# Decoder step: expert results combined in the router's five blocks of 104 tokens, combine weights kept in SBUF

## The chip, the cores and the metric

One NeuronCore of a Trainium2 chip runs the whole program. The metric is device time of one execution in microseconds (us). The five engines have instruction streams of their own and meet at semaphores: TensorE (PE, with its weight loads as PEld), VectorE (DVE), ScalarE (ACT), GpSimd (POOL) and SyncE (SP), which only issues transfers. Transfers run on 16 DMA engines that all the queues share. In the profile q1 is SP's queue, q10 is ACT's, q0 is POOL's.

## The reference

The kernel computes one inference step of a decoder with two layers for 512 prompt tokens and 8 sample tokens, 520 in all, with a model width of 1024. Each layer is a mixer, then a mixture of 16 experts, then a gated embedding. The change lies in the second of these:

```python
def hier_moe(x, w_rg, b_rg, w_re, b_re, w_gate, w_up, w_down):
    ...
    w_sel = jax.nn.softmax(e_val, axis=-1) * p_group
    expert_id = g_idx * EXPERTS_PER_GROUP + e_idx
    combine = jnp.sum(jax.nn.one_hot(expert_id, N_EXPERTS, dtype=jnp.float32) * w_sel[..., None], axis=1).astype(x.dtype)
    y = jnp.zeros_like(xf)
    for e in range(N_EXPERTS):
        hid = jax.nn.silu(xf @ w_gate[e]) * (xf @ w_up[e])
        y = y + combine[:, e:e + 1] * (hid @ w_down[e])
    return y.reshape(shp)
```

Every token has two experts, so there are 1040 expert rows of 1024 numbers, and two combine weights per token.

## The kernel before

The program is written by hand, engine by engine, with every wait in the code. One layer goes through these stages:

- **Router.** The tokens stand as five blocks of 104 (RT = 104, NRT = 5), one token per partition. DVE computes the two combine weights of every token into `wts[104, 2, 5]` (lines 1725 and 1726) long before the experts are through. ACT writes the normalised tokens to `x_rows` in DRAM, five transfers of 104 rows each (line 1143).
- **Expert loop.** For each of the 16 experts SP loads three weight units of 2 MB (gate, up, down) into a ring of six (line 601). ACT copies each half unit into a rounded high part (line 1162), DVE subtracts to get the low part (line 1748), PE multiplies with both (lines 2377 to 2379). SP may issue the next unit into a slot when PE has used its last half. POOL gathers each expert's tokens from `x_rows` (line 819), three experts ahead, and scatters its result rows to `y_rows` in DRAM (line 824).
- **The combine weights' detour.** The combine stage takes tokens in other blocks than the router: four of 128 and one of 8. So POOL, behind the scatter of expert 4, writes `wts` to `w_rows` in DRAM (line 853, two transfers), and behind the scatter of expert 6 reads it back as `w128` and `w8` (lines 859 and 861, three transfers). Ahead of the write it loads the rows of the embedding, `p_tok` and `p_smp` (lines 849 and 851).
- **Combine.** When all the rows have been scattered, SP loads them: the 8 sample tokens first into `y8` (line 648), then per 128-token block two transfers of 512 KB into the ring slots `y0` and `y1` (line 651). For each block ACT multiplies the first expert's rows by their weight (lines 1252 and 1255), DVE multiplies the second's and adds (lines 1832 and 1835, `weigh_second`), PE turns the block into channel order by eight transposes (line 2020, called by `turn_rows`), and DVE adds it to the residual `hT` (line 1864, `add_block`). The blocks come in the order 4 (the samples), 0, 1, 2, 3. PE's projections of the embedding (`pvalue`, line 2065, eight of them) and DVE's copies of their results (line 1870) are interleaved with the blocks by hand.
- **Gate.** The next products (lines 2531 to 2533) need all the blocks added.

The address of `y8` in the shared arena is also used by temporary tiles of earlier and later stages. Tokens stand on partitions in these tiles, so a weighing is 1024 elements long for a block of 8 tokens as for one of 128.

Of the kernel before, what the change touches and what calls it, by code (L numbers as in the profile page):

```python
# [162 lines left out]
def decoder_step(nc, a, out):  # L163

    with ExitStack() as ctx:
# [16 lines left out]
        w_rows = [nc.dram_tensor(f"w_rows{i}", (2, T), F32, kind="Internal").ap() for i in range(2)]  # L182
# [32 lines left out]
        w128 = sb("w128", [P, 2, 4])  # L215
        w8 = sb("w8", [TS, 2])
# [139 lines left out]
        y8 = shaped(arena[0:TS, ar.at:ar.at + 2 * D], (2, D))  # L356
# [70 lines left out]
        s_wrow, s_wload = sem("s_wrow"), sem("s_wload")  # L427
# [17 lines left out]
        def unit(n):  # L445
            return slots[SLOT[n]][0][:]
# [104 lines left out]
        def _(sp):  # L551
# [34 lines left out]
            for layer in range(2):  # L586
# [61 lines left out]
                sp.dma_start(y8, y_rows[layer].rearrange("(k t) d -> t k d", k=2)[TP:T]).then_inc(s_yg[4], 16)  # L648
                for i in range(4):
                    for k in range(2):  # L650
                        sp.dma_start(unit(UNIT[("y", layer, k)])[:, i * D:(i + 1) * D],
                                     y_rows[layer][k * T + i * P:k * T + (i + 1) * P, :]).then_inc(s_yg[i], 16)
# [12 lines left out]
        def _(pool):  # L665
# [126 lines left out]
            for layer in range(2):  # L792
# [41 lines left out]
                for e in range(NE):  # L834
                    if e + GATHERS < NE:

                        pool.wait_ge(s_xtf, NE * layer + e + 1)
                        gather(e + GATHERS)
                    if not e:
                        pool.wait_ge(s_tab, routed + 1)  # L840
                    pool.wait_ge(s_y, NE * layer + e + 1)
                    if e >= 2:

                        pool.wait_ge(s_ys[e % 2], 16 * (NE // 2 * layer + e // 2))
                    scatter(e)
                    if e == 4:

                        pool.wait_ge(s_tab, routed + 2)
                        pool.dma_start(p_tok, a["p_prompt"][layer, 0].rearrange("(i p) c -> p i c", p=P)
                                       ).then_inc(s_pin[0], 16)  # L850
                        pool.dma_start(p_smp, a["p_sample"][layer, :, 0, :]).then_inc(s_pin[1], 16)
                        for k in range(2):
                            pool.dma_start(w_rows[layer][k].rearrange("(i r) -> r i", r=RT), wts[:, k, :],
                                           allow_slow_non_contiguous=True).then_inc(s_wrow, 16)
                    if e == 6:

                        pool.wait_ge(s_wrow, 32 * (layer + 1))
# [62 lines left out]
        def _(act):  # L920
# [201 lines left out]
            for layer in range(2):  # L1122
# [126 lines left out]
                act.wait_ge(s_wload, 48 * (layer + 1))  # L1249
                y0 = unit(UNIT[("y", layer, 0)])  # L1250
                act.wait_ge(s_yg[4], 16 * (layer + 1))
                nc.scalar.activation(y8[:, 0, :], y8[:, 0, :], ACT.Copy, scale=w8[:, 0:1]).then_inc(s_ya, 1)
                for i in range(4):
                    act.wait_ge(s_yg[i], 32 * (layer + 1))
                    nc.scalar.activation(y0[:, i * D:(i + 1) * D], y0[:, i * D:(i + 1) * D], ACT.Copy,
                                         scale=w128[:, 0, i:i + 1]).then_inc(s_ya, 1)
# [111 lines left out]
        def _(dve):  # L1368
# [285 lines left out]
            for layer in range(2):  # L1654
# [174 lines left out]
                def weigh_second(i):  # L1829
                    dve.wait_ge(s_ya, NRT * layer + (i + 2 if i < 4 else 1))  # L1830
                    if i < 4:
                        v.scalar_tensor_tensor(y0[:, i * D:(i + 1) * D], y1[:, i * D:(i + 1) * D], w128[:, 1, i:i + 1],
                                               y0[:, i * D:(i + 1) * D], ALU.mult, ALU.add).then_inc(s_yc, 1)
                    else:
                        v.scalar_tensor_tensor(y8[:, 0, :], y8[:, 1, :], w8[:, 1:2], y8[:, 0, :], ALU.mult, ALU.add
                                               ).then_inc(s_yc, 1)
# [22 lines left out]
                def add_block(i):  # L1859

                    s = drain_wait(dve, "combine", (layer, i))
                    n = P if i < 4 else TS
                    h = hT[:, :, i * P:i * P + n]
                    v.tensor_tensor(h, h, s.rearrange("p a b -> p (a b)")[:, 0:KT * n].rearrange("p (k c) -> p k c", c=n),
# [151 lines left out]
        def _(pe):  # L2016
# [303 lines left out]
            for layer in range(2):  # L2320
# [180 lines left out]
                def turn_rows(i):  # L2501
# [4 lines left out]
                    pe.wait_ge(s_yc, NRT * layer + (i + 2 if i < 4 else 1))  # L2506
                    for d in range(KT):
                        if i < 4:
                            ins = tr(s[:, d // 4, (d % 4) * P:(d % 4 + 1) * P], y0[:, i * D + d * P:i * D + (d + 1) * P], P)
                        else:  # L2510
                            ins = tr(s[:, 0, d * TS:(d + 1) * TS], y8[:, 0, d * P:(d + 1) * P], TS)
# [211 lines left out]
```

## Time and profile before

| | |
|---|---|
| time, median of 3 runs | 1351.64 us (1346.49 to 1356.22) |
| the profiled execution's own time | 1350.1 us |
| its span, first to last instruction | 1348.4 us |
| PE busy | 1267.9 us (94%) |
| DVE busy | 1012.1 us (75%) |
| ACT busy | 714.2 us (53%) |
| POOL busy | 249.2 us (18%) |
| DMA queue q1 (SP), share of 16 engines | 51.3% |
| DMA queue q0 (POOL), share of 16 engines | 11.6% |

The profile is of one execution. A table of stretches gives, for each stretch of the span, how long each engine was busy, the granted clock of PE as a part of full speed, the mean busy share of the 16 DMA engines and the rate they moved. A list of waits says how long an engine stood idle and what released it. The chain of waits follows the work that ended last back in time. PE ends the experts' products near 613 us in layer 0 and near 1249 us in layer 1; the combine stages follow, to about 640 and 1276 us.

### The profile page before, as it was taken

To read this page: it belongs to the slowest core of one execution; us is meant where nothing else is said; L and a number is where in the kernel's file an instruction comes from. 1 tells how busy PE (TensorE), PEld (TensorE's weight loads), DVE (VectorE), ACT (ScalarE), POOL (GpSimd) and SP (SyncE) were. 2 spreads that over 40 slices of the span, in tenths; PEclk is the share of its full clock that TensorE was granted. 3 is DMA by queue.
4 is the path that set the end of the run, shared out by engine and by line. 5 is a ranking of instruction groups with operands and counts; after the bars stand their busy time and mean duration, and the time that the engine had idled before them with its cause. 6 is when DMAs were issued, how large, how long until landed. Compare 5 with 4: busy or idle time off the path is not lost.

```text
span 1348.4 us, 16970 instructions
## 1 busy us (share of the span) xinstructions
PE 1267.9 (94%) x6599; PEld 1007.8 (75%) x6600; DVE 1012.1 (75%) x1025; ACT 714.2 (53%) x661; POOL 249.2 (18%) x259
## 2 busy tenths in 40 slices
PE   7999999979999999998999999997999999999897
PEld 5885455967788788776778884597778878887676
DVE  3698656367988888885746999845799888997664
ACT  4001564354688777773740013534577877886464
POOL 2231354001123322210001001100212322220000
PEclk9998999999999999999999999999999999999997
DMA  9879263164899999985460003016599999997301
GB/s 340 307 264 365 95 250 128 64 251 157 315 371 354 323 369 376 369 329 208 150 249 1 1 0 126 8 63 239 189 338 389 360 333 381 394 376 273 147 1 64
DMA packets 121719, 314.13 MB, mean 233 GB/s; under 512 B 9036, under 2 KB 9696, under 8 KB 119584
## 3 DMA queue, kind: packets, MB, share of 16 engines
q1 hardware_dynamic: 105806, 251.94, 51.3%
q0 software_dynamic: 13616, 56.54, 11.6%
q10 hardware_dynamic: 2234, 4.75, 0.9%
q8 instruction: 46, 0.75, 0.2%
q14 instruction: 17, 0.14, 0.0%
HBM read 304.20 MB, written 26.70 MB: 245 GB/s over the span
## 4 chain that ended last, share of the span: by engine, by line
PE 45%; DVE 4%; DMA 2%; ACT 2%; issue 1%; POOLq 0%; SPq 0%; DVEq 0%; PEldq 0%; ACTq 0%
PE ps L2065 9%; PE ps L2377 6%; PE ps L2379 6%; PE ps L2378 6%; PE ps L2300 3%; PE ps L2020 3%; PE ps L2531 2%; PE ps L2532 2%; PE ps L2533 2%; PE ps L2597 2%; DMA ring<-in_w_gate_e 2%; PE ps L2609 1%; PE ps L2028 1%; PE ps L2644 1%; PE ps L2543 1%
## 5 line engine op out<-in xcount | busy, mean ns | idle before, releaser
L2378 PE MATMUL ps<-ring_parts,arena_parts 128*128 128x512 f32 x768 | 299.6, 390 | 0.0
L1748 DVE TENSOR_TENSOR ring_parts<-ring,arena_parts 128x2048 fp32r<-128x2048 f32 x96 | 219.1, 2290 | 36.6 <-ACT arena_parts L1162 35.5
L1748 DVE TENSOR_TENSOR ring_parts<-ring,xnT_parts 128x2048 fp32r<-128x2048 f32 x96 | 218.4, 2289 | 33.2 <-ACT xnT_parts L1162 31.8
L1162 ACT ACTIVATE arena_parts<-ring 128x2048 fp32r<-128x2048 f32 x96 | 182.4, 1915 | 79.4 <-PE ps L2379 41.4
L1162 ACT ACTIVATE xnT_parts<-ring 128x2048 fp32r<-128x2048 f32 x96 | 182.5, 1916 | 73.8 <-PE ps L2379 52.7
L2065 PE MATMUL ps<-xnT,ring 128*128 128x260 f32 x896 | 198.2, 383 | 3.1 <-DVE arena L1433 1.6
L2065 PEld LDWEIGHTS ps<-xnT,ring 128*128 128x128 f32 x896 | 169.7, 190 | 31.0 <-issue 2.7
L2377 PE MATMUL ps<-arena_parts 128*128 128x512 f32 x384 | 154.2, 402 | 13.4 <-DVE arena_parts L1752 5.3
L2378 PEld LDWEIGHTS ps<-ring_parts,arena_parts 128*128 128x128 f32 x768 | 144.8, 189 | 28.9
L2377 PE MATMUL ps<-xnT_parts,arena_parts 128*128 128x512 f32 x384 | 152.9, 398 | 7.0 <-DVE arena_parts L1752 4.5
L2379 PE MATMUL ps<-arena_parts 128*128 128x512 f32 x384 | 150.9, 393 | 0.0
L2379 PE MATMUL ps<-xnT_parts,arena_parts 128*128 128x512 f32 x384 | 149.9, 390 | 0.0
L824 POOL DMA_INDIRECT y_rows<-arena,tab_i x32 | 65.1, 2035 | 457.8 <-ACT arena L1174 418.7
L819 POOL DMA_INDIRECT arena<-x_rows,tab_i x32 | 73.5, 2296 | 136.1 <-issue 69.8
L2020 PE MATMUL ps<-ident,arena 128*128 128x128 f32 (+6 forms) x613 | 84.2, 283 | 15.2 <-DMA arena<-in_x_prompt 7.1
L1927 DVE SCALAR_TENSOR_TENSOR arena<-arena,wdw 128x512 f32<-128x512 f32 x120 | 93.2, 777 | 4.9 <-DVE arena L1953 0.2
L2020 PEld LDWEIGHTS ps<-ident,arena 128*128 128x128 f32 (+6 forms) x613 | 74.3, 146 | 28.3 <-issue 7.7
L2377 PEld LDWEIGHTS ps<-arena_parts 128*128 128x128 f32 x384 | 72.6, 189 | 29.6 <-issue 11.2
L2377 PEld LDWEIGHTS ps<-xnT_parts,arena_parts 128*128 128x128 f32 x384 | 72.1, 188 | 23.9 <-DVE arena_parts L1752 5.5
L2379 PEld LDWEIGHTS ps<-arena_parts 128*128 128x128 f32 x384 | 72.2, 188 | 16.9
L2379 PEld LDWEIGHTS ps<-xnT_parts,arena_parts 128*128 128x128 f32 x384 | 72.1, 188 | 15.7
L2300 PE MATMUL ps<-arena_parts,ring_parts 128*128 128x260 f32 x448 | 76.1, 283 | 0.0
(351 smaller groups left out, 1864.5 us busy)
## 6 DMA issues: line engine op xcount, KB each, us to landing
ring<-in_w_gate_e SPq DMA_DIRECT2D x32, 2048.0 KB, 18.0
ring<-in_w_up_e SPq DMA_DIRECT2D x32, 2048.0 KB, 16.6
ring<-in_w_down_e SPq DMA_DIRECT2D x32, 2048.0 KB, 18.4
ring<-in_w_ple_gate SPq DMA_DIRECT2D x4, 2048.0 KB, 8.1
ring<-y_rows SPq DMA_DIRECT2D x16, 512.0 KB, 7.4
ring<-in_w_in_c SPq DMA_DIRECT2D x4, 2048.0 KB, 9.0
ring<-in_w_in_ab SPq DMA_DIRECT2D x3, 2048.0 KB, 44.8
x_rows<-arena ACTq DMA_DIRECT2D x10, 416.0 KB
```

The source lines that it names most:

```text
L819: pool.indirect_dma_start(xg[:, e % GATHERS, :], None, x_rows[layer], bass.IndirectOffsetOnAxis(ap=tab_i[:, 0, e * BLK:e * BLK + 1], axis= ...
L824: pool.indirect_dma_start(y_rows[layer], bass.IndirectOffsetOnAxis(ap=tab_i[:, 1, e * BLK:e * BLK + 1], axis=0), yo[:, e % 2, :], None, bo ...
L1162: nc.scalar.activation(high[hu0 % 4], unit(n)[:, at:at + HU], ACT.Copy).then_inc(s_hi, 1)
L1748: v.tensor_tensor(w_lo, w, high[hu0 % 4].bitcast(F32), ALU.subtract).then_inc(s_lo, 1)
L1927: link(v.scalar_tensor_tensor(y, x, tap, y, ALU.mult, ALU.add))
L2020: return nc.tensor.transpose(dst, src, ident[0:n, 0:n])
L2065: ins = mm(s[:, half, 0:HALF], w[:, k, :], x[:, half * HALF:(half + 1) * HALF], start=(k == 0), stop=(k == n - 1))
L2300: ins = mm(s[:, half, 0:HALF], w, x[:, half * HALF:(half + 1) * HALF], start=start and not n, stop=stop and n == 2)
L2377: mm(ps[:, bank, :], x, w, start=start, stop=False)
L2378: mm(ps[:, bank, :], x, w_lo, start=False, stop=False)
L2379: return mm(ps[:, bank, :], x_lo, w, start=False, stop=stop)
L2531: mm(s[:, 0, :], hi[:, k, cols], gx_hi[:, k, :], start=(k == 0), stop=False)
```

## The change

The combine stage takes the router's own blocks: five of 104 tokens. `wts` then has the weights in the place where they are needed. `w_rows`, `w128`, `w8`, the five small transfers per layer, and POOL's and ACT's waits for them go. The last block, `y_last`, has 104 partitions in place of the 8 of `y8`, and is still the first that is loaded, weighed, turned and added.

```diff
-        w_rows = [nc.dram_tensor(f"w_rows{i}", (2, T), F32, kind="Internal").ap() for i in range(2)]
...
-        y8 = shaped(arena[0:TS, ar.at:ar.at + 2 * D], (2, D))
+        y_last = shaped(arena[0:RT, ar.at:ar.at + 2 * D], (2, D))
...
-                sp.dma_start(y8, y_rows[layer].rearrange("(k t) d -> t k d", k=2)[TP:T]).then_inc(s_yg[4], 16)
+                sp.dma_start(y_last, y_rows[layer].rearrange("(k t) d -> t k d", k=2)[4 * RT:T]).then_inc(s_yg[4], 16)
                 for i in range(4):
                     for k in range(2):
-                        sp.dma_start(unit(UNIT[("y", layer, k)])[:, i * D:(i + 1) * D],
-                                     y_rows[layer][k * T + i * P:k * T + (i + 1) * P, :]).then_inc(s_yg[i], 16)
+                        sp.dma_start(unit(UNIT[("y", layer, k)])[0:RT, i * D:(i + 1) * D],
+                                     y_rows[layer][k * T + i * RT:k * T + (i + 1) * RT, :]).then_inc(s_yg[i], 16)
...
-                        for k in range(2):
-                            pool.dma_start(w_rows[layer][k].rearrange("(i r) -> r i", r=RT), wts[:, k, :],
-                                           allow_slow_non_contiguous=True).then_inc(s_wrow, 16)
-                    if e == 6:
-
-                        pool.wait_ge(s_wrow, 32 * (layer + 1))
-                        for k in range(2):
-                            pool.dma_start(w128[:, k, :], w_rows[layer][k, 0:TP].rearrange("(i p) -> p i", p=P),
-                                           allow_slow_non_contiguous=True).then_inc(s_wload, 16)
-                        pool.dma_start(w8[:], w_rows[layer][:, TP:T].rearrange("k p -> p k"),
-                                       allow_slow_non_contiguous=True).then_inc(s_wload, 16)
...
-                act.wait_ge(s_wload, 48 * (layer + 1))
+                act.wait_ge(s_tab, 2 * layer + 1)
...
-                nc.scalar.activation(y8[:, 0, :], y8[:, 0, :], ACT.Copy, scale=w8[:, 0:1]).then_inc(s_ya, 1)
+                nc.scalar.activation(y_last[:, 0, :], y_last[:, 0, :], ACT.Copy, scale=wts[:, 0, 4:5]).then_inc(s_ya, 1)
...
-                    n = P if i < 4 else TS
-                    h = hT[:, :, i * P:i * P + n]
+                    h = hT[:, :, i * RT:(i + 1) * RT].rearrange("p (a k) c -> p a k c", a=2)
...
+                    rows = y0[0:RT, i * D:(i + 1) * D] if i < 4 else y_last[:, 0, :]
                     for d in range(KT):
-                        if i < 4:
-                            ins = tr(s[:, d // 4, (d % 4) * P:(d % 4 + 1) * P], y0[:, i * D + d * P:i * D + (d + 1) * P], P)
-                        else:
-                            ins = tr(s[:, 0, d * TS:(d + 1) * TS], y8[:, 0, d * P:(d + 1) * P], TS)
+                        ins = tr(s[:, d // 4, (d % 4) * RT:(d % 4 + 1) * RT], rows[:, d * P:(d + 1) * P], RT)
```

ACT's other four weighings and DVE's `weigh_second` change in the same way, to 104 rows and to `wts`.

On POOL, in the expert loop of layer 0 from the scatter of expert 4 to the scatter of expert 7, these rows stood before (L819 is a gather, L824 a scatter, `w` stands for `w128` and `w8`):

```order
L824 DMA y_rows<-arena,tab_i 1040x1024
L849 DMA arena<-in_p_prompt 128x4x256
L851 DMA arena<-in_p_sample 8x256
L853 DMA w_rows<-wts 104x5x1 x2
L819 DMA arena<-x_rows,tab_i 128x1024
L824 DMA y_rows<-arena,tab_i 1040x1024
L819 DMA arena<-x_rows,tab_i 128x1024
L824 DMA y_rows<-arena,tab_i 1040x1024
L859 DMA w<-w_rows 128x4x1 x2
L861 DMA w<-w_rows 8x2x1
L819 DMA arena<-x_rows,tab_i 128x1024
L824 DMA y_rows<-arena,tab_i 1040x1024
```

The same stretch in the changed kernel, with its own line numbers (L815 a gather, L820 a scatter):

```order
L820 DMA y_rows<-arena,tab_i 1040x1024
L845 DMA arena<-in_p_prompt 128x4x256
L847 DMA arena<-in_p_sample 8x256
L815 DMA arena<-x_rows,tab_i 128x1024
L820 DMA y_rows<-arena,tab_i 1040x1024
L815 DMA arena<-x_rows,tab_i 128x1024
L820 DMA y_rows<-arena,tab_i 1040x1024
L815 DMA arena<-x_rows,tab_i 128x1024
L820 DMA y_rows<-arena,tab_i 1040x1024
```

Five transfers are gone, two of them writes; the embedding's rows are loaded in the same place.

On DVE, in the combine stage of layer 0 from the weighing of block 4 to the weighing of block 1, before (L1870 copies a projection, L1864 adds a block to `hT`):

```order
L1835 SCALAR_TENSOR_TENSOR arena<-arena,w 8x1024
L1870 COPY arena<-ps 128x520
L1832 SCALAR_TENSOR_TENSOR ring<-ring,w 128x1024
L1864 TENSOR_TENSOR hT<-hT,ps 128x8x8
L1870 COPY arena<-ps 128x520
L1832 SCALAR_TENSOR_TENSOR ring<-ring,w 128x1024
L1864 TENSOR_TENSOR hT<-hT,ps 128x8x128
```

and in the changed kernel:

```order
L1818 SCALAR_TENSOR_TENSOR arena<-arena,wts 104x1024
L1852 COPY arena<-ps 128x520
L1818 SCALAR_TENSOR_TENSOR ring<-ring,wts 104x1024
L1846 TENSOR_TENSOR hT<-hT,ps 128x8x104
L1852 COPY arena<-ps 128x520
L1818 SCALAR_TENSOR_TENSOR ring<-ring,wts 104x1024
L1846 TENSOR_TENSOR hT<-hT,ps 128x8x104
```

The order stays; the add of block 4 grows from 64 to 832 elements per partition, and the other four shrink from 1024 to 832. PE's transposes stay in their places too, 40 per layer, each now 104 columns wide (before, eight were 8 wide and 32 were 128 wide).

## Rows read from the trace of the kernel before

**Rows 1.** Stretches of the expert loops of layer 0, then layer 1.
```profile
core 0: us, PE busy (x) PEld busy (x) DVE busy (x) ACT busy (x) POOL busy (x), PEclk, DMA share, GB/s
380.00:420.00 40.00, 40.00 (x193) 33.22 (x192) 36.34 (x21) 31.41 (x23) 9.96 (x4) 1.00 1.02 373
436.00:445.00 9.00, 9.00 (x43) 7.46 (x42) 8.49 (x6) 7.37 (x7) 1.35 (x1) 1.00 0.86 86
...
1075.00:1085.00 10.00, 10.00 (x48) 8.26 (x47) 8.73 (x6) 7.96 (x7) 2.11 (x2) 1.00 0.84 106
```

**Rows 2.** Page, issues: KB each, median us to landing; then `wts` transfers alone.
```profile
arena<-in_p_prompt POOLq DMA_DIRECT2D x2, 512.0 KB, 9.1
...
w<-w_rows POOLq DMA_DIRECT2D x4, 2.0 KB, 6.5
...
L853 POOL DMA_DIRECT2D w_rows<-wts x4: 897/938/980, 429.2 to 1069.1; - x4
...
DMA to landing us min/median/max: 10.4/11.9/14.2
```

**Rows 3.** Landing of down units issued from 400 to 440, then 440 to 500 us.
```profile
DMA to landing us min/median/max: 10.0/11.3/12.6
...
DMA to landing us min/median/max: 21.6/22.6/24.3
```

**Rows 4.** Waits of ACT, 436 to 480 us: total us, times, longest.
```profile
ACT arena_parts L1162 <- DMA ring<-in_w_gate_e: 3.3, 1, 3.3
```

**Rows 5.** Waits of PE, 430 to 615 us, then 1068 to 1252 us.
```profile
PE ps L2377 <- DVE arena_parts L1752: 3.4, 6, 1.7
...
PE ps L2377 <- DVE arena_parts L1752: 2.5, 1, 2.5
```

**Rows 6.** Stretches: 104-row writes outstanding; then layer 1's loads of `y_rows`.
```profile
938.00:943.00 5.00, 1.44 (x12) 1.28 (x12) 4.26 (x12) 1.71 (x1) 0.00 (x0) 0.89 0.86 344
...
1258.00:1266.00 8.00, 6.63 (x39) 5.54 (x38) 7.02 (x8) 3.38 (x3) 0.00 (x0) 1.00 1.02 401
```

**Rows 7.** ACT in time: start, us, then idle before. Layer 0, then layer 1.
```profile
621.66 1.15 ACT L1252 ACTIVATE arena<-arena,w 8x1024 f32<-8x1024 f32 x1 [3.23 <-DMA arena<-y_rows]
625.79 1.15 ACT L1255 ACTIVATE ring<-ring,w 128x1024 f32<-128x1024 f32 x1 [2.98 <-DMA ring<-y_rows]
...
633.39 1.15 ACT L1255 ACTIVATE ring<-ring,w 128x1024 f32<-128x1024 f32 x1 [1.35 <-DMA ring<-y_rows]
...
1256.81 1.15 ACT L1252 ACTIVATE arena<-arena,w 8x1024 f32<-8x1024 f32 x1 [2.27 <-DMA arena<-y_rows]
```

**Rows 8.** DVE in order of time, combine stage of layer 0, then of layer 1.
```profile
623.94 1.26 DVE L1835 SCALAR_TENSOR_TENSOR arena<-arena,w 8x1024 f32<-8x1024 f32 x1
...
632.44 1.27 DVE L1832 SCALAR_TENSOR_TENSOR ring<-ring,w 128x1024 f32<-128x1024 f32 x1
633.63 1.22 DVE L1864 TENSOR_TENSOR hT<-hT,ps 128x1024 f32<-128x1024 f32 x1
634.76 0.69 DVE L1870 COPY arena<-ps 128x520 f32<-128x520 f32 x1
635.38 1.27 DVE L1832 SCALAR_TENSOR_TENSOR ring<-ring,w 128x1024 f32<-128x1024 f32 x1
...
1261.58 1.26 DVE L1835 SCALAR_TENSOR_TENSOR arena<-arena,w 8x1024 f32<-8x1024 f32 x1
```

**Rows 9.** The chain of waits: start, us, what. Layer 0's end, then layer 1.
```profile
638.46 1.23 DVE hT L1864
...
1262.99 0.63 PE ps L2020 x8
1263.62 1.95 PE ps L2065 x8
1265.57 0.87 PE ps L2020 x8
...
1275.23 1.23 DVE hT L1864
```

**Rows 10.** Stretches near the combine stages, for the granted clock.
```profile
641.00:645.00 4.00, 3.63 (x9) 2.89 (x10) 3.27 (x6) 4.00 (x8) 0.00 (x0) 0.57 1.04 353
...
1249.00:1256.00 7.00, 4.87 (x20) 3.60 (x19) 0.00 (x0) 3.92 (x4) 0.97 (x1) 0.76 0.14 45
```

More of the change, by code:

```diff
@@ L214, in decoder_step @@
         wts = sb("wts", [RT, 2, NRT])
-        w128 = sb("w128", [P, 2, 4])
-        w8 = sb("w8", [TS, 2])
         page_all = sb("page_all", [P, TS * PAGES], I32)
@@ L426, in decoder_step @@
         s_yc, s_ya = sem("s_yc"), sem("s_ya")
-        s_wrow, s_wload = sem("s_wrow"), sem("s_wload")
         s_scattered = sem("s_scattered")
@@ L1248, in _ @@
                 gate_high(0)
-                act.wait_ge(s_wload, 48 * (layer + 1))
+                act.wait_ge(s_tab, 2 * layer + 1)
                 y0 = unit(UNIT[("y", layer, 0)])
                 act.wait_ge(s_yg[4], 16 * (layer + 1))
-                nc.scalar.activation(y8[:, 0, :], y8[:, 0, :], ACT.Copy, scale=w8[:, 0:1]).then_inc(s_ya, 1)
+                nc.scalar.activation(y_last[:, 0, :], y_last[:, 0, :], ACT.Copy, scale=wts[:, 0, 4:5]).then_inc(s_ya, 1)
                 for i in range(4):
                     act.wait_ge(s_yg[i], 32 * (layer + 1))
-                    nc.scalar.activation(y0[:, i * D:(i + 1) * D], y0[:, i * D:(i + 1) * D], ACT.Copy,
-                                         scale=w128[:, 0, i:i + 1]).then_inc(s_ya, 1)
+                    rows = y0[0:RT, i * D:(i + 1) * D]
+                    nc.scalar.activation(rows, rows, ACT.Copy, scale=wts[:, 0, i:i + 1]).then_inc(s_ya, 1)
                 for k in range(KT):
@@ L1830, in weigh_second @@
                     dve.wait_ge(s_ya, NRT * layer + (i + 2 if i < 4 else 1))
-                    if i < 4:
-                        v.scalar_tensor_tensor(y0[:, i * D:(i + 1) * D], y1[:, i * D:(i + 1) * D], w128[:, 1, i:i + 1],
-                                               y0[:, i * D:(i + 1) * D], ALU.mult, ALU.add).then_inc(s_yc, 1)
-                    else:
-                        v.scalar_tensor_tensor(y8[:, 0, :], y8[:, 1, :], w8[:, 1:2], y8[:, 0, :], ALU.mult, ALU.add
-                                               ).then_inc(s_yc, 1)
+                    first, second = (t[0:RT, i * D:(i + 1) * D] for t in (y0, y1)) if i < 4 else (y_last[:, 0, :],
+                                                                                                  y_last[:, 1, :])
+                    v.scalar_tensor_tensor(first, second, wts[:, 1, i:i + 1], first, ALU.mult, ALU.add
+                                           ).then_inc(s_yc, 1)
                 def gate_low_half(q):
@@ L1861, in add_block @@
                     s = drain_wait(dve, "combine", (layer, i))
-                    n = P if i < 4 else TS
-                    h = hT[:, :, i * P:i * P + n]
-                    v.tensor_tensor(h, h, s.rearrange("p a b -> p (a b)")[:, 0:KT * n].rearrange("p (k c) -> p k c", c=n),
+                    h = hT[:, :, i * RT:(i + 1) * RT].rearrange("p (a k) c -> p a k c", a=2)
+                    v.tensor_tensor(h, h, s[:, :, 0:4 * RT].rearrange("p a (k c) -> p a k c", c=RT),
                                     ALU.add).then_inc(s_drained["dve"], 1)
@@ L2506, in turn_rows @@
                     pe.wait_ge(s_yc, NRT * layer + (i + 2 if i < 4 else 1))
+                    rows = y0[0:RT, i * D:(i + 1) * D] if i < 4 else y_last[:, 0, :]
                     for d in range(KT):
-                        if i < 4:
-                            ins = tr(s[:, d // 4, (d % 4) * P:(d % 4 + 1) * P], y0[:, i * D + d * P:i * D + (d + 1) * P], P)
-                        else:
-                            ins = tr(s[:, 0, d * TS:(d + 1) * TS], y8[:, 0, d * P:(d + 1) * P], TS)
+                        ins = tr(s[:, d // 4, (d % 4) * RT:(d % 4 + 1) * RT], rows[:, d * P:(d + 1) * P], RT)
                     filled(ins)
```

## The prediction

> **What bounds the kernel now.** I read the page first: PE is busy for 94% of the span, so a removed wait counts only where PE, or what comes behind it, stood still for it. Then I took the table of stretches through both expert loops, the landing times of the small transfers, the waits of ACT and PE there, and at last the two combine stages in order of time.
>
> The expert loop is PE's, with nothing to spare on the DMA side: from 380 to 420 us PE is busy all the time, and the 16 DMA engines too, at 373 GB/s [rows 1]. Once in each layer there is a hole: from 436 to 445 us they move 86 GB/s, from 1075 to 1085 us 106 GB/s, while their busy share is still 0.86 and 0.84 [rows 1]. They are held, not idle. At 373 GB/s the missing bytes are (373-86)x9/373 = 6.9 us of transfer in layer 0 and (373-106)x10/373 = 7.2 us in layer 1. What lies at both places is POOL's write of the combine weights, 2 KB in single numbers, issued from 429.2 us in layer 0 and up to 1069.1 us in layer 1, which takes 10.4 to 14.2 us to land [rows 2]: 429.2 + 14.2 is 443 us, 1069.1 + 14.2 is 1083, about the ends of the holes. A down unit of 2 MB lands 11.3 us after its issue ahead of the hole and 22.6 us behind it [rows 3]. ACT then stands 3.3 us for a gate unit [rows 4], DVE is late by it, and PE waits for DVE's low parts: 3.4 us in six waits in layer 0 from 430 us to the last expert, the longest 1.7, and a single one of 2.5 us in layer 1 [rows 5].
>
> **The change part by part.** The sum is made against the profiled execution's own 1350.1 us (span 1348.4); the median of three runs, 1351.64, is 1.5 us above it, and I add the difference to that.
>
> *The write of the weights goes.* With it goes the hole, if the write makes it. The bound from above is all of PE's waits behind it, 3.4 + 2.5 = 5.9 us. The 6.9 and 7.2 us of transfer are not the gain, since the ring's full slots covered the rest. The bound from below is 0, if something else makes the hole. In between: the first long waits, 1.7 + 2.5 = 4.2 us, follow the hole directly; the other five of layer 0, 1.7 us together, are waits for weights that stay late. I take all 5.9: without 6.9 us of lost transfer the units should stay ahead for the rest of the loop, as they did up to 436 us.
>
> *The read back goes* (6.5 us to land [rows 2], three transfers), and POOL's issues with it, 0.94 us for each write. POOL is idle between scatters and its gathers run three experts ahead, so their cover is PE's work on three experts: nothing. If that cover were gone, a gather would come some 2 to 4 us earlier. ACT's wait for the loaded weights becomes a wait for the table that was made before the first expert: nothing, and nothing is queued behind it that was not before.
>
> *The loads of the combine stage.* The bytes are the same, but block 4 is the first load and grows from 64 KB to 832 KB (852 thousand bytes). Also 104 rows do not fill the 16 engines: while the router's 104-row writes were outstanding, the busy share was 0.86 at 344 GB/s; the 128-row loads of `y_rows` ran at 1.02 and 401 GB/s [rows 6]. At 344 a block of 104 takes 852/344 = 2.5 us. Before, blocks came (633.39-625.79)/3 = 2.5 us apart [rows 7]. So a smaller block is not sooner, and there are five in place of four and a scrap. The Trainium skill, on its page "DMA: Bandwidth & Descriptors", section "Why a DMA increments its semaphore by 16 and not by 1", says that a transfer runs on the largest number of engines up to 16 that divides its slowest dimension, which is 13 for 104 rows. By that rule the rate would be 401x13/16 = 326 GB/s and a block 2.6 us, and the sum below would be 5.8 in place of 5.9 us; 0.86 of the engines busy agrees with 13 of 16.
>
> *Layer 0's combine.* ACT began on the 8 sample tokens at 621.66 us and DVE at 623.94 [rows 7, 8]. The new block 4 carries 786 thousand bytes more, 2.3 us at 344 GB/s: it lands at about 624.0. Its upper bound is 625.79, when the old block 0 (as many rows on each engine) had landed behind the samples [rows 7]. With ACT's 1.15 us, DVE weighs block 4 at W = 625.1 to 626.9. Block 0 follows 2.5 us later. From there DVE is the slower: a weighing takes 1.19 us to the next instruction, an add 1.13, a copy 0.62 [rows 8]; the add of 832 in place of 1024 elements takes 1.13x832/1024 = 0.92, so 2.73 us per block. Three such steps, then the last weighing, an add and a copy (2.73), put the last add at W + 2.5 + 3x2.73 + 2.73 = W + 13.4, and it ends 1.0 later: 639.5 to 641.3. It ended at 638.46 + 1.23 = 639.7 [rows 9]. So -0.2 to +1.6 us, and I take +0.8, the middle, since what delays the old block 0 is not seen.
>
> *Layer 1's combine.* ACT began on the samples at 1256.81, DVE only at 1261.58, as it had come late from other work [rows 7, 8]. The new block 4 is there at 1256.81 + 2.3 + 1.15 = 1260.3: hidden. From 1262.99 on PE sets the pace [rows 9]: eight 8-wide transposes 0.63 us, a projection 1.95, eight 128-wide ones 0.87. A 104-wide set is 0.87x104/128 = 0.71. Block 4's costs 0.08 more, four others 0.16 less each, the last add 0.23 less: -0.8 us. If block 4 landed as late as layer 0's upper bound, about 1.8 us more, DVE would start 0.5 us late: -0.3.
>
> *The sum:* -3.4 - 2.5 + 0.8 - 0.8 = -5.9 us, so 1344.2 us for an execution like the profiled one, and **1345.7 us** beside the median.
>
> One thing has no sign. In two stretches the clock was granted at the lower of its two levels (1.2 in place of 2.4 GHz) for a part: 0.57 in 641 to 645 us behind layer 0's combine, 0.76 in 1249 to 1256 us at the start of layer 1's [rows 10]. Each cost some 1.7 us (4x0.43, 7x0.24). Each stage had one and could have none or two, so I give it 1.7 us in either direction per stage.
>
> **The rivals.**
> *The hole stays* because the load of the embedding's rows makes it, issued just ahead. For: same place in both layers. Against: it is 512 KB, lands in 9.1 us [rows 2], at about 437 us, when the hole has only begun, and the write is not through until its end. Then only the combine stages count: 0, or 1351.6 us.
> *The weights are the limit anyway.* For: the DMA share of 1.02 at 380 to 420 us [rows 1] is a full load; the five small waits of layer 0 come back later. Against: PE was never short up to then. Gain 4.2 us: 1347.4.
> *The other side: the rows of a block share 8 engines.* 104 divides by 8 too, and a load of `y_rows` has another shape than the router's writes. Then the rate is 344x8/13 = 212 GB/s, a block 4.0 us, and the last of five lands 20 us after the transfers begin in place of about 11. They begin shortly before the samples were seen to land (621.66 and 1256.81 [rows 7]), say at 621.3 and 1256.5. In layer 0 the last block lands at 641.3, and with ACT 1.15, DVE 1.28, transposes 0.71 and an add of 1.0 the stage ends at 645.5, 5.8 us late; in layer 1 likewise 1256.5 + 20 + 4.1 = 1280.6, against 1275.23 + 1.23 = 1276.5 [rows 9], 4.1 late. The loss of 9.9 takes the 5.9 and leaves +4.0: 1355.6 us. It decides from about 9 engines down: there a block takes 3.6 us, and both stages lose about what the expert loops give. Against: the 344 GB/s of [rows 6].
>
> **How the numbers follow.** Likeliest (all the waits go, loads as in rows 6): 0.67. Weights the limit: 0.16. The hole stays: 0.12. Eight engines: 0.05. The likeliest's own range: -5.9 with -1.0 for an early block 4 in layer 0 and -3.4 for the clock gives 1341.3; with +0.8 and +0.5 for late blocks and 1.7 for the clock it is 1348.7. Beyond it the range takes in the second and third cases; the three runs before themselves lie from 1346.49 to 1356.22. So 1340 to 1352. About 1% is what a measurement of this kernel can tell from no change, 13.5 us here. No case reaches that in either direction, and what is left is what I have not seen: faster 0.04, within 0.92, slower 0.04.
>
> **What would show it.** In the changed profile the stretch 436 to 445 us should move some 370 GB/s; down units should land in about 11 us all through the loop; PE's waits for DVE's low parts behind 430 us should be under 0.5 us in each layer. ACT should begin on block 4 some 2.3 to 4.1 us later than on the samples before, counted from the end of the experts, blocks should follow 2.5 us apart, and PE's sets of transposes should take 0.71 us. The prediction is wrong if the hole is still there, if blocks come 4 us apart, or if the expert loop ends no sooner.

## The result and the profile after

The changed kernel takes 1360.43 us (median, 1355.33 to 1363.48) beside 1350.89 us for the kernel before on the same chip: ratio 1.0064, 95% interval 1.0044 to 1.0084. By the ratio it is slower by 0.64%, 8.6 us (the medians lie 9.5 us apart), where 5.9 us of gain were forecast. That is within the 1% named above as the bound, but outside the predicted range and of the other sign. The profiled execution took 1355.3 us (span 1353.5), the quickest of its eight, so its stages are compared one by one and not by the span.

The hole is gone. The table of stretches of the changed kernel, over the places of [rows 1] (columns as there):

```profile
436.00:445.00 9.00, 9.00 (x43) 7.41 (x42) 7.79 (x5) 7.61 (x6) 5.00 (x2) 1.00 1.05 396
1075.00:1085.00 10.00, 10.00 (x47) 8.24 (x46) 8.99 (x6) 7.68 (x6) 2.47 (x2) 1.00 1.05 393
```

86 GB/s have become 396, and 106 have become 393. The six waits of PE for L1752 in [rows 5] went with it. All of PE's waits from 430 to 612 us (last number: the longest):

```profile
PE ps L2359 <- DVE arena_parts L1761: 1.9, 1, 1.9
PE ps L2002 <- ACT arena L1159: 1.1, 1, 1.1
PE ps L2047 <- issue: 1.0, 1, 1.0
```

What is left stands at the end of the loop, and the kernel before has the first of them too (1.9 us, for L1776 there).

The loss is in the combine stages. ACT in order of time, first block 4 and two others of layer 0, then three blocks of layer 1 (start, length; in brackets the idle time before and what ended it):

```profile
618.88 1.15 ACT L1237 ACTIVATE arena<-arena,wts 104x1024 f32<-104x1024 f32 x1 [7.52 <-DMA arena<-y_rows]
622.65 1.15 ACT L1241 ACTIVATE ring<-ring,wts 104x1024 f32<-104x1024 f32 x1 [2.62 <-DMA ring<-y_rows]
626.61 1.15 ACT L1241 ACTIVATE ring<-ring,wts 104x1024 f32<-104x1024 f32 x1 [2.81 <-DMA ring<-y_rows]
...
1263.48 1.15 ACT L1241 ACTIVATE ring<-ring,wts 104x1024 f32<-104x1024 f32 x1 [2.93 <-DMA ring<-y_rows]
1267.61 1.15 ACT L1241 ACTIVATE ring<-ring,wts 104x1024 f32<-104x1024 f32 x1 [2.98 <-DMA ring<-y_rows]
1271.74 1.15 ACT L1241 ACTIVATE ring<-ring,wts 104x1024 f32<-104x1024 f32 x1 [2.98 <-DMA ring<-y_rows]
```

A block of 852 thousand bytes comes every 4.1 us in layer 1 and about 3.5 in layer 0 (the mean of four steps); in [rows 7] the larger block of 128 tokens came every 2.5. ACT waits for a load each time, and PE behind it. One such block on DVE and PE, layer 1:

```profile
1268.79 1.28 DVE L1818 SCALAR_TENSOR_TENSOR ring<-ring,wts 104x1024 f32<-104x1024 f32 x1 [1.31 <-ACT ring L1241]
1269.99 1.01 DVE L1846 TENSOR_TENSOR hT<-hT,ps 128x832 f32<-128x832 f32 x1
...
1270.22 0.90 PE L2002 MATMUL ps<-ident,ring 104*128 104x104 f32 x8 [1.46 <-DVE ring L1818]
...
1270.96 1.94 PE L2047 MATMUL ps<-arena,ring 128*128 128x260 f32 x8
```

PE stands 1.46 us for every block where [rows 9] had no gap. The stretches around the two sets of loads:

```profile
612.00:632.00 20.00, 16.06 (x76) 12.61 (x74) 12.67 (x13) 4.59 (x4) 0.00 (x0) 0.89 0.77 213
1252.00:1275.00 23.00, 16.25 (x84) 13.05 (x83) 13.83 (x14) 4.92 (x5) 0.00 (x0) 0.95 0.75 185
```

The DMA share of 0.75 to 0.77 is near 13 of 16 engines, and the trace's packet records have 13 rows under way at almost any moment. But the rate is 213 and 185 GB/s, not 344: the engines that run are each slower. In the packet records a row of 4 KB takes 159 ns in the combine stage of the kernel before, and 224 (layer 0) and 258 ns (layer 1) here (medians).

Stages in us, worked out from the starts and ends of instructions in the profiled executions (expert loop: from the start of the first product with the tokens' low parts, L2379 in the kernel before, to the start of the last; combine: from there to the end of the last add; in the last column the mean of two successive experts that nothing disturbs, from start to start). The other rows are the experiments below.

| kernel | loop 0 | combine 0 | loop 1 | combine 1 | one expert |
|---|---|---|---|---|---|
| before | 299.0 | 26.8 | 294.6 | 27.4 | 17.78 |
| after | 296.3 | 32.0 | 293.4 | 33.7 | 17.88 |
| after, 128-row loads | 296.5 | 27.1 | 294.9 | 28.1 | 17.88 |
| after, 128-row loads, old place of the arena | 293.4 | 27.2 | 293.4 | 30.1 | 17.78 |

The 30.1 of the last row has the lower clock in it: 0.50 was granted from 1256 to 1259 us of that profile and 0.78 from there to 1264.

### The profile page after: what moved, and what is told of

Same layout as the page of the kernel before. It is cut to its first block, busy times and chain, and to the rows that moved or that the text cites. A ratio compares the mean times of both kernels' runs of the same rounds, so it can differ in the third digit from the quotient of the medians.

```text
span 1353.5 us, 16960 instructions
## 1 busy us (share of the span) xinstructions
PE 1268.5 (94%) x6599; PEld 1006.5 (74%) x6600; DVE 1015.0 (75%) x1025; ACT 718.2 (53%) x661; POOL 242.4 (18%) x249
## 4 chain that ended last, share of the span: by engine, by line
PE 45%; DVE 3%; DMA 3%; ACT 2%; issue 1%; SPq 0%; POOLq 0%; DVEq 0%; PEldq 0%; ACTq 0%
PE ps L2047 8%; PE ps L2359 6%; PE ps L2361 6%; PE ps L2360 6%; PE ps L2282 3%; DMA ring<-y_rows 3%; PE ps L2511 2%; PE ps L2512 2%; PE ps L2513 2%; PE ps L2577 2%; PE ps L2002 2%; PE ps L2589 1%; PE ps L2010 1%; PE ps L2624 1%; PE ps L2523 1%
## 5 line engine op out<-in xcount | busy, mean ns | idle before, releaser
L1733 DVE TENSOR_TENSOR ring_parts<-ring,xnT_parts 128x2048 fp32r<-128x2048 f32 x96 | 219.5, 2291 | 32.3 <-ACT xnT_parts L1147 30.1
L820 POOL DMA_INDIRECT y_rows<-arena,tab_i x32 | 59.6, 1862 | 462.3 <-ACT arena L1159 462.3
L815 POOL DMA_INDIRECT arena<-x_rows,tab_i x32 | 80.3, 2510 | 134.0 <-DMA x_rows<-arena 122.1
L2002 PE MATMUL ps<-ident,arena 128*128 128x128 f32 (+7 forms) x613 | 82.7, 280 | 17.5 <-DMA arena<-in_x_prompt 6.6
L2002 PEld LDWEIGHTS ps<-ident,arena 128*128 128x128 f32 (+7 forms) x613 | 73.4, 143 | 30.2 <-issue 10.3
```

The lines of the kernel that those rows point to most:

```text
L815: pool.indirect_dma_start(xg[:, e % GATHERS, :], None, x_rows[layer], bass.IndirectOffsetOnAxis(ap=tab_i[:, 0, e * BLK:e * BLK + 1], axis= ...
L820: pool.indirect_dma_start(y_rows[layer], bass.IndirectOffsetOnAxis(ap=tab_i[:, 1, e * BLK:e * BLK + 1], axis=0), yo[:, e % 2, :], None, bo ...
L1733: v.tensor_tensor(w_lo, w, high[hu0 % 4].bitcast(F32), ALU.subtract).then_inc(s_lo, 1)
L2002: return nc.tensor.transpose(dst, src, ident[0:n, 0:n])
```

## Experiments on the loads

Each ratio in these sections is to the kernel before, timed beside the run on the same chip; its 95% interval reaches some 0.2 to 0.3% to either side, so a difference of two ratios is known to about 0.3%.

**104 rows as 96 and 8.** Are 13 engines in place of 16 the trouble?

```diff
-sp.dma_start(unit(UNIT[("y", layer, k)])[0:RT, ...], y_rows[layer][at:at + RT, :])
+for r0, r1 in ((0, 96), (96, RT)):
+    sp.dma_start(unit(UNIT[("y", layer, k)])[r0:r1, ...], y_rows[layer][at + r0:at + r1, :])
```

> The changed kernel, with each load of 104 rows from y_rows made as two: 96 rows, then 8. Same blocks, same places, same bytes. Theory T1 (a 104-row load runs on 13 of the 16 engines, and those 13 are slow as well: 3.5 to 4.1 us per block in the changed kernel's trace): 96 rows run on 16 engines, blocks come 2.2 to 2.7 us apart again, and the time is 1345 us (1341 to 1349). Rival T2 (it is the block of 104 itself, its place in DRAM at multiples of 104 rows, that is slow to read): blocks stay 3.5 to 4.1 us apart, 1360 us (1356 to 1364). Rival T3 (the number of SP's issues sets the pace): 18 issues of 0.4 us take 7.5 us, so blocks come about 1.7 us apart at the least and nothing is lost; no different from T1.

Measured 1355.84 us, ratio 1.0019 (0.9992 to 1.0046); combine stages 31.8 and 30.7 us. Half a per cent better than the changed kernel, but far from the 1345 of a load at full rate, and in layer 1 the blocks came 3.5 to 3.7 us apart (the last 2.6). T1 as it stands missed: sixteen engines are not enough. Rival T2, the place in DRAM, is settled below.

**The kernel before with 104 + 24 rows.** The same bytes on the same partitions as before, cut in two.

```diff
-sp.dma_start(unit(UNIT[("y", layer, k)])[:, ...], y_rows[layer][at:at + P, :])
+for r0, r1 in ((0, RT), (RT, P)):
+    sp.dma_start(unit(UNIT[("y", layer, k)])[r0:r1, ...], y_rows[layer][at + r0:at + r1, :])
```

> The kernel before, with its blocks of 128, but each 128-row load of y_rows made as 104 rows and 24 rows. T1: the part of 104 rows is slow here too, blocks come 4.1 to 4.7 us apart in place of 2.5, both combine stages end some 5 us later, 1361 us (1357 to 1368). T2 (the places of the 104-row blocks): blocks come 2.5 to 2.9 us apart, 1351 to 1353 us.

Measured 1365.99 us, ratio 1.0087 (1.0058 to 1.0116). ACT in layer 1 in this kernel:

```profile
1274.11 1.15 ACT L1257 ACTIVATE ring<-ring,w 128x1024 f32<-128x1024 f32 x1 [4.33 <-DMA ring<-y_rows]
1279.59 1.15 ACT L1257 ACTIVATE ring<-ring,w 128x1024 f32<-128x1024 f32 x1 [4.34 <-DMA ring<-y_rows]
```

Blocks come 5.5 us apart, over the 4.1 to 4.7 that T1 expected, so the cut alone more than doubles the time of a block, with nothing else changed. The 2.5 to 2.9 of T2 fell.

**112 rows.** Sixteen engines with seven rows each, one transfer for a block.

```diff
-sp.dma_start(unit(UNIT[("y", layer, k)])[0:RT, ...], y_rows[layer][at:at + RT, :])
+sp.dma_start(unit(UNIT[("y", layer, k)])[0:112, ...], y_rows[layer][at:at + 112, :])
```

> The changed kernel, but blocks 0 to 3 are loaded with 112 rows each, from the same first row, of which 104 are used; block 4 is loaded as 96 and 8 rows. T1: 112 rows are 7 on each of 16 engines, 2.3 us per block at 401 GB/s, 1345 us (1341 to 1349), like e1 with fewer issues. T2: 3.7 to 4.4 us per block, 1361 us.

Measured 1354.15 us, ratio 1.0019 (0.9990 to 1.0049), between the two times that were expected. ACT in layer 1, 3.5 us apart in place of 2.3 by T1 or 3.7 to 4.4 by T2:

```profile
1263.97 1.15 ACT L1244 ACTIVATE ring<-ring,wts 104x1024 f32<-104x1024 f32 x1 [2.37 <-DMA ring<-y_rows]
1267.48 1.15 ACT L1244 ACTIVATE ring<-ring,wts 104x1024 f32<-104x1024 f32 x1 [2.36 <-DMA ring<-y_rows]
```

**Loads by themselves.** Groups of eight transfers of 4-KB rows, one group after the other, nothing else running.

```diff
+for i in range(8):
+    eng.dma_start(ring[0:rows, i, :], where[at:at + rows, :]).then_inc(s_t[n], 16)
+eng.wait_ge(s_t[n], 128)
```

> Nothing of the decoder step: only loads by themselves, so that the cost of a load's shape stands alone (the outputs are zeros). Fifteen tests one after the other, each of 8 transfers issued back to back and then waited for, rows of 4 KB: loads of 128, 104 (first rows 104 apart, then 128 apart), 112, 96, 120, 64 rows from an input; 128 rows with first rows 104 apart; 104, 128 and 104 rows from an internal DRAM tensor; stores of 104 rows; 104 and 24 rows by turns; then 104 and 128 rows issued by POOL. T1 (the shape alone): 128 rows run at about 400 GB/s, 104 at 205 to 250, also 112 and 96 clearly under 350, whatever the first row and the tensor. T2 (the place): 104 rows with first rows 128 apart run at 330 or more, and 128 rows with first rows 104 apart are slow. T4 (neither: what surrounds the loads in the combine stage): all loads of 104 rows run at 330 GB/s or more here.

Stretches inside the groups, in this order: loads of 128 rows, 104, 112, 96, 120 and 64, loads of 128 rows whose first rows lie 104 apart, then stores of 104 rows (last columns: DMA share, GB/s):

```profile
18.00:29.00 11.00, 0.00 (x0) 0.00 (x0) 1.00 0.98 379
31.00:48.00 17.00, 0.00 (x0) 0.00 (x0) 1.00 0.78 197
68.00:80.00 12.00, 0.00 (x0) 0.00 (x0) 1.00 1.02 292
83.00:95.00 12.00, 0.00 (x0) 0.00 (x0) 1.00 1.00 251
97.00:114.00 17.00, 0.00 (x0) 0.00 (x0) 1.00 0.95 226
117.00:126.00 9.00, 0.00 (x0) 0.00 (x0) 1.00 1.03 218
129.00:140.00 11.00, 0.00 (x0) 0.00 (x0) 1.00 0.94 375
...
192.00:204.00 12.00, 0.00 (x0) 0.00 (x0) 1.00 0.76 278
```

Every count but 128 is slow, those with a full DMA share too. By the packet records a row takes 159 ns in loads of 128, and from 228 (112 rows) to 321 ns (64 rows) in the others. Other first rows in DRAM, another DRAM tensor and POOL in place of SP as the issuer left 104 rows at 200 to 269 GB/s, and 128 rows with the first rows of the 104-row blocks kept 375: T2 falls. The stores of 104 rows keep 159 ns a row: they lose the three idle engines and no more.

**The same rows on other partitions.** Is it the count, or the place in SBUF?

```diff
+tests = [[(0, 128)], [(0, 64)], [(64, 128)], [(32, 96)], [(0, 64), (64, 128)], [(0, 32)], [(48, 80)],
+         [(0, 104)], [(24, 128)], [(32, 96), (0, 32), (96, 104)], [(0, 96)], [(32, 128)], ...]
```

> The kernel leaves the whole computation out and writes zeros; it only times groups of eight loads of 4-KB rows from DRAM into SBUF. What changes now is the partitions that the rows go to. In the first set of loads eight of 128 rows moved 369 GB/s, eight of 64 rows on partitions 0 to 63 moved 204, eight of 104 rows 197; a row took 159, 321 and 274 ns. Theory A (the place decides): engines that write to partitions of one group slow each other, and a load of other than 128 rows hands the engines rows of which several fall into one group at the same time. Then 64 rows on partitions 32 to 95 move as fast as 128 do, 350 GB/s or more, at 159 ns for a row, while 64 rows on 0 to 63 and on 64 to 127 stay near 204; 32 rows on 0 to 31 near 200; 96 rows on 32 to 127 and 104 on 24 to 127 between 190 and 300. Theory B (the count decides): 64 rows move about 204 GB/s on whichever partitions, 104 about 200. The 104 rows cut into 64 (partitions 32 to 95), 32 (0 to 31) and 8 (96 to 103) move 230 to 300 GB/s by theory A, under 210 by theory B. The ground for theory A: the Trainium skill, page "SBUF — State Buffer", section "Door 1: The DMA port swizzle", states that a load's rate goes by how many of 16 ports its partitions reach, that 0 to 63 reach 8 of them and 64 to 127 the other 8; by that page 32 to 95 reach all 16.

Stretches inside the groups: 128 rows; 64 rows on partitions 0 to 63, on 64 to 127, on 32 to 95; 0 to 63 and 64 to 127 by turns; 104 rows on 0 to 103, on 24 to 127; 104 as 64 + 32 + 8; last, the end of the group on 32 to 95 by itself:

```profile
2.00:12.00 10.00, 0.00 (x0) 0.00 (x0) 1.00 1.01 397
15.00:24.00 9.00, 0.00 (x0) 0.00 (x0) 1.00 1.02 217
27.00:36.00 9.00, 0.00 (x0) 0.00 (x0) 1.00 1.00 215
40.00:46.00 6.00, 0.00 (x0) 0.00 (x0) 1.00 0.88 318
49.00:66.00 17.00, 0.00 (x0) 0.00 (x0) 1.00 1.03 238
...
83.00:98.00 15.00, 0.00 (x0) 0.00 (x0) 1.00 0.84 208
101.00:116.00 15.00, 0.00 (x0) 0.00 (x0) 1.00 0.84 210
120.00:134.00 14.00, 0.00 (x0) 0.00 (x0) 1.00 0.93 235
...
44.00:46.00 2.00, 0.00 (x0) 0.00 (x0) 1.00 0.94 367
```

For 64 rows the place decides. On partitions 32 to 95 they go at 159 ns a row (median of the packet records) and 318 GB/s over six microseconds, 367 in the last two of these; the same count on 0 to 63 takes 319 ns and moves 217 GB/s. The group as a whole moved 273 GB/s, under the 350 expected, as it starts and ends within 7.7 us and dips to 54 rows in one microsecond midway. Cutting 104 rows by places gives 235 in place of 208 GB/s, at the low end of the 230 to 300 expected. Moving 104 rows to the other end (24 to 127) gains nothing, and two halves loaded by turns move 238 GB/s though together they fill all 128 partitions. The Trainium skill, page "SBUF — State Buffer", section "Door 1: The DMA port swizzle (why `[64,N]` ≈ `[32,N]`)", states that partitions 0 to 63 reach 8 of 16 ports and 64 to 127 the others, and that 32 partitions further a port comes again; the trace agrees, with 217, 215 and 367 GB/s. By that map 104 rows, if they are given to 13 engines eight in a row, would have the engines of rows 0 to 31 and of 32 to 63 on the same ports at the same time. How the rows of 104 are dealt to the engines no record shows, so that last step is argued, not shown: why 104 rows are slow stays open, that they are slow as loads is shown.

**The cure: every block loaded as 128 rows.** The blocks of 104 stay; the 24 further rows are loaded and not used.

```diff
-sp.dma_start(unit(UNIT[("y", layer, k)])[0:RT, ...], y_rows[layer][at:at + RT, :])
+sp.dma_start(unit(UNIT[("y", layer, k)])[:, ...], y_rows[layer][at:at + P, :])
```

> The changed kernel, but every block of 104 tokens is loaded as 128 rows from its first row on (the last 24 are not used; y_rows has 24 spare rows). So the shape of the loads is that of the kernel before, and the first rows are those of the change. T1 (shape): blocks come 2.5 to 2.7 us apart, both combine stages end near the old length (27 to 29 us from the last expert product), the time is 1346 us (1343 to 1349). T2 (place): blocks stay 3.5 to 4.1 us apart or more, 1358 us or more.

Measured 1350.23 us, ratio 0.9968 (0.9946 to 0.9989): 0.96% below the changed kernel though 23% more bytes are loaded. ACT in layer 1:

```profile
1263.62 1.15 ACT L1246 ACTIVATE ring<-ring,wts 104x1024 f32<-104x1024 f32 x1 [1.41 <-DMA ring<-y_rows]
1266.24 1.15 ACT L1246 ACTIVATE ring<-ring,wts 104x1024 f32<-104x1024 f32 x1 [1.47 <-DMA ring<-y_rows]
```

The blocks are 2.6 us apart again and the combine stages back at 27.1 and 28.1 us. But 1346 was expected, and 4 us are still missing.

## Experiments on the detour of the weights

**The kernel before without write and read back** (all combine weights one; that part is left out).

```diff
-pool.dma_start(w_rows[layer][k].rearrange("(i r) -> r i", r=RT), wts[:, k, :], ...)
+link(pool.memset(w128[:], 1.0))
```

> The kernel before without the detour alone: w_rows is neither written nor read, w128 and w8 hold ones (so the two experts' rows are added without their weights). Blocks of 128 and all loads as before. My theory: the hole in both expert loops goes and with it PE's waits of 3.4 and 2.5 us: 1345 us (1343 to 1347). Rival (what the expert loops save is lost again further on, at the layer's start or at the lower clock): 1349 to 1351 us.

The whole time, 1411.3 us, says nothing: with other weights in layer 0 the tokens of layer 1 go to other experts, some get more than the 128 places of one pass, and further passes follow. The loops do say something: 293.4 us in each layer, and no expert between the third and the fifteenth over 17.80 us.

**The detour put back into the changed kernel**, where nobody uses what it loads.

```diff
+pool.dma_start(w_rows[layer][k].rearrange("(i r) -> r i", r=RT), wts[:, k, :], ...)
+pool.dma_start(w128[:, k, :], w_rows[layer][k, 0:TP].rearrange("(i p) -> p i", p=P), ...)
```

> The changed kernel with the detour put back, unused: w_rows is written and read as before, and ACT waits for it. It gives the detour's price beside the changed kernel's 1360.4 us. My theory: the hole in both expert loops is back, PE waits 4 to 7 us for it, 1366 us (1364 to 1369). Rival (the detour costs nothing, as the time before and after would have it if the combine stage were unchanged): 1360 us.

Measured 1364.0 us, ratio 1.0087 (1.0059 to 1.0115). The hole is back in layer 0, and in layer 1 it lies a little later:

```profile
436.00:445.00 9.00, 9.00 (x43) 7.46 (x42) 8.42 (x5) 7.37 (x6) 1.80 (x1) 1.00 1.03 100
...
1085.00:1095.00 10.00, 10.00 (x47) 8.27 (x46) 9.05 (x6) 7.65 (x7) 2.95 (x2) 1.00 0.84 143
```

So the detour makes the hole: put back, it is there; taken away, it is not. Of its two parts only the time tells: the read back is issued from 466 us in layer 0 of the kernel before (468 here), when the hole is over, which leaves the write. One expert in layer 0 then took 24.26 us in place of 17.8, but layer 1's loop lost under half a microsecond: what a hole costs varies, perhaps with how full the ring is when it comes, which was not followed. And 3.1 us between this kernel and the changed one (0.23%) is less than the loops lose by the hole. An undisturbed expert told why: it took 17.78 us here and in the kernel before, and 17.88 in the changed kernel and in its versions with 96, 112 and 128 rows.

## Experiments on the arena's place

**The two small tiles back, unused.** `w128` and `w8` stood ahead of the shared arena in SBUF. In the program the arena begins at byte 164608 of each partition with them and at 164544 without, as tiles are placed in steps of 32 bytes (64 bytes apart, not the 40 of the tiles' shapes that the expectation names).

```diff
 wts = sb("wts", [RT, 2, NRT])
+sb("w128", [P, 2, 4])
+sb("w8", [TS, 2])
```

> The changed kernel with the two small tiles of the kernel before (32 and 8 bytes for each partition) still allocated and never used. It computes the same. In the traces so far an undisturbed expert takes 17.87 us in every kernel without the detour and 17.77 in those with it, from the first experts on, which eats some 1.5 us of what each layer's loop should gain. Theory A (addresses): the two tiles stood ahead of the big buffer that the experts' operands lie in, and without them it begins 40 bytes lower in each partition; with the tiles back an expert takes 17.77 us, layer 1's loop 291.9 us in place of 293.4, and the whole is about 3 us below the changed kernel: ratio to before 1.004. Theory B (the work beside it): the pace comes from the transfers and instructions of the detour or from what replaced them, and an expert still takes 17.87, layer 1's loop 293.4, ratio 1.0064 as the changed kernel.

Measured 1355.17 us, ratio 1.0018 (1.0001 to 1.0034): 0.46% below the changed kernel, twice the 3 us that theory A expected, though the tiles are never touched. An expert takes 17.78 us, layer 0's loop 293.4. Layer 1's loop stayed at 293.4 us where theory A expected 291.9: its last expert took 1.5 us longer than in the changed kernel, with a granted clock of 0.84 from 1236 to 1247 us in place of 1.00.

**The same with 128-row loads.**

> The changed kernel with 128-row loads of each block and the two unused small tiles still allocated. It computes the same. The combine stages stay at 27 to 28 us as with the 128-row loads alone. Theory A (addresses): an expert takes 17.77 us, the two loops together are 3 us shorter than with 128-row loads alone, ratio to before 0.9945 (0.9968 less 0.0023), some 1346 us. Theory B (the work beside it): nothing changes, 17.87 us for an expert, ratio 0.9968.

Measured 1344.18 us, ratio 0.9928 (0.9906 to 0.9951), the quickest of those timed more than once: 0.72% below the kernel before. The page's groups of products, the kernel before, then the changed kernel, then this one (partitions and sizes, count, busy time, mean ns of one, idle before):

```profile
L2378 PE MATMUL ps<-ring_parts,arena_parts 128*128 128x512 f32 x768 | 299.6, 390 | 0.0
...
L2379 PE MATMUL ps<-xnT_parts,arena_parts 128*128 128x512 f32 x384 | 149.9, 390 | 0.0
```

```profile
L2360 PE MATMUL ps<-ring_parts,arena_parts 128*128 128x512 f32 x768 | 301.7, 393 | 0.0
...
L2361 PE MATMUL ps<-xnT_parts,arena_parts 128*128 128x512 f32 x384 | 151.5, 395 | 0.0
```

```profile
L2367 PE MATMUL ps<-ring_parts,arena_parts 128*128 128x512 f32 x768 | 300.3, 391 | 0.0
...
L2368 PE MATMUL ps<-xnT_parts,arena_parts 128*128 128x512 f32 x384 | 149.9, 390 | 0.0
```

These products, which read the arena, are slower by 2 to 5 ns of 390 where it begins at 164544.

**Which places are good?** Three more, each the version with 128-row loads and one unused tile of 32, 192 or 320 bytes.

```diff
+sb("spare", [P, 8])     # 32 bytes; 48 and 80 numbers for the others
```

> The changed kernel with 128-row loads and one unused tile of 32 bytes for each partition ahead of the big buffer. It computes the same. In the program the buffer begins at byte 164608 of a partition in the kernel before (a multiple of 128 and of 256) and at 164544 in the changed kernel (64 past a multiple of 128), since tiles are placed in steps of 32 bytes; here it begins at 164576, 96 past a multiple of 128. Read is the time of an undisturbed expert, not the whole time. Theory A1 (the buffer has to begin at a multiple of 64 past something, or of 32): the pace is that of one of the two, 17.77 us. Theory A2 (it has to begin at a multiple of 128, or of 256): 17.87 us or more.

> The changed kernel with 128-row loads and one unused tile of 192 bytes for each partition ahead of the big buffer, which then begins at 164736: a multiple of 128, not of 256. It computes the same. Read is the time of an undisturbed expert. If a multiple of 128 is enough, 17.77 us; if a multiple of 256 is wanted, 17.87 us or more.

> The changed kernel with 128-row loads and one unused tile of 320 bytes for each partition ahead of the big buffer, which then begins at 164864. It computes the same. Read is the time of an undisturbed expert; so far it was 17.77 us with the buffer at 164608, 17.89 at 164544, 18.05 at 164576 and 18.04 at 164736. Of these only 164608 is a multiple of 256, and so is 164864. Theory A3 (a multiple of 256 is fast): 17.77 us. Theory A4 (no such multiple decides; the pace goes by the buffer's place against other buffers, or by the compiled program as a whole): any other value, most likely between 17.85 and 18.1.

One group of the page of each, in this order:

```profile
L2366 PE MATMUL ps<-ring_parts,arena_parts 128*128 128x512 f32 x768 | 304.3, 396 | 0.0
```

```profile
L2366 PE MATMUL ps<-ring_parts,arena_parts 128*128 128x512 f32 x768 | 304.8, 397 | 0.0
```

```profile
L2366 PE MATMUL ps<-ring_parts,arena_parts 128*128 128x512 f32 x768 | 300.3, 391 | 0.0
```

An expert took 18.05 us with the arena at 164576, 18.04 at 164736 and 17.78 at 164864; the single times were 1355.86, 1353.18 and 1345.19 us. A multiple of 128 is not enough (164736). Both multiples of 256 that were tried are quick, all three other places slow. Whether 256 is the rule, and what in the reading of the operands makes it, five places cannot say.

## Why the prediction was wrong, point by point

- **The loads, the step that failed.** "Also 104 rows do not fill the 16 engines" was right, and so was the busy share of 13. "At 344 a block of 104 takes 852/344 = 2.5 us" was not: it took 3.5 and 4.1 us. The rate was read from a stretch with the router's writes, and writes of 104 rows keep their 159 ns a row where loads do not. Nor was it the writes' alone: of the bytes moved from 938 to 943 us (packets, MB, share of 16 engines) ACT's queue q10, with the writes, had somewhat over half, and SP's loads of weights on q1 the rest:

```profile
q10 hardware_dynamic: 273, 0.97, 47.3%
q1 hardware_dynamic: 371, 0.75, 38.7%
```

So neither the 344 GB/s nor the share of 0.86 in [rows 6] told how a 104-row transfer runs by itself. And "+0.8" and "-0.8" became 32.0 - 26.8 = +5.2 and 33.7 - 27.4 = +6.3 us in the profiled pair. The first of that is block 4: ACT began on it 4.3 and 4.8 us later than on the samples before, counted from the end of the experts, in place of 2.3 to 4.1. The two timed pairs with 104 and with 128 rows (one with the arena in either place) put the loss at 0.90 and 0.96%, 12 to 13 us.

- **A term that was not in the sum.** The diff takes two small tiles out of SBUF, and the prediction counted nothing for it. It moves the arena by 64 bytes: 1.0064 - 1.0018 and 0.9968 - 0.9928, so 0.40 to 0.46%, 5.4 to 6.2 us. The loops show 16 x 0.1 us in each layer of it, 3.2 in all; where the rest lies was not followed.
- **The hole.** "With it goes the hole, if the write makes it" held, and the rival that it stays fell. Its size was too small: 1.0087 - 1.0018 and 1 - 0.9928 make 0.69 to 0.72%, some 9.5 us, not 5.9. In the kernel before the expert at the hole in layer 0 took 19.76 us in place of 17.78, and the six from the second behind it 18.24 to 18.60: 5.6 us in all, against the 3.4 of PE's listed waits for DVE. In layer 1 one expert took 20.61: 2.8 us, near the 2.5. These 8.4 us are within the interval of 0.72% (0.49 to 0.94%). The step that was too small is the choice of PE's listed waits as the bound from above: an expert behind the hole also lost time that no listed wait holds.
- **A sign that failed.** Down units were to land in about 11 us all through the loop. In the changed kernel they took 16.0 us (issued from 400 to 440 us) and 17.9 (440 to 500), with no wait of PE behind them before the loop's end; the time to landing was no measure of the hole.
- **Layer 1's loop** still became only 1.2 us shorter from the kernel before to the quickest one, since there another expert took 23.06 us in place of 21.46. The stretch around it had a granted clock of 0.93, the same one before had 1.00: the term without a sign, 1.6 us where 1.7 was put, but inside the expert loop, where the prediction had not placed it.
- **The rival of the weights as the limit** fell: after the hole went, nothing came back; experts 3 to 15 are level in both layers.
- **The other side** had the place and nearly the price there, a block of "4.0 us" and 9.9 us lost in the two stages where the profiled pair has 11.5, but not the cause: 13 engines ran, each slower. That its price came near is luck. It got 0.05 because its evidence against was the wrong one, [rows 6].
- **Small terms** came out: an add of 832 took 0.93 us to DVE's next instruction (0.92 forecast), a 104-wide set of transposes 0.90 on its row, 0.74 to the next instruction (0.71).

The three parts, taken one after the other, are -0.72% for the detour, +0.90% for the loads and +0.46% for the place. That they sum to the measured +0.64% is no test, as each is the difference of two neighbouring ratios. In another order the loads cost 0.96%, the place 0.40% and the detour 0.69%, so the parts hardly change each other as far as the intervals tell. With the last two undone the change gives a ratio of 0.9928, where the forecast was 1345.7/1351.64 = 0.9956: the same way, with a larger gain from the hole than the sum had.

## What to carry to other kernels

Price a load from a load on the same partitions, never from a store: of the loads of `y_rows` that were tried in this kernel, only those onto all 128 partitions ran at full rate, and loading 24 rows that nobody needs was quicker than leaving them out. A diff that only removes tiles moves every tile behind them; compare the start of the operand buffers before and after, and the mean time of one product, before crediting or blaming anything else. When a change is a bundle, run each part alone in both settings of the others: here a gain of some 9.5 us hid behind two losses that the change did not need.

## What the runs showed of the hardware

- Writing 2 KB in single numbers to DRAM beside full-rate loads kept the 16 engines busy (0.84 to 1.03) at 86 to 143 GB/s in place of 373 for some 9 us, whenever it was in the program.
- A load of 4-KB rows took 159 ns a row (median) on 128 partitions or on 32 to 95, 318 to 321 on 0 to 63 or 64 to 127, and 224 to 284 for 104 rows; stores of 104 rows took 159.
- The 128x512 products of `ring_parts` and `arena_parts` that read a buffer starting at byte 164608 or 164864 of a partition were 2 to 7 ns of 390 quicker than with it at 164544, 164576 or 164736: 0.10 to 0.27 us per expert.
